# Seams of two sparse layers: six blocks on the unnormalised input, half blocks around the last attention values, output products handed over branch by branch

### Which function is being tuned?

```python
def hybrid_layer(x, norm_g, w_in, ...):            # twice
    h = rmsnorm(x, norm_g)
    proj = h @ w_in
    # proj: nsa_q, nsa_kv, nsa_g, pool_in, conv_in, fox_qkv, fox_f, gate_in, merge_in
    o_nsa, o_pool, o_conv, o_fox = ...             # four branches, each T x 256
    acc = None
    for i, o in enumerate((o_nsa, o_pool, o_conv, o_fox)):
        branch = (o * jax.nn.silu(gates[:, :, i])) @ w_branch[i]
        term = jax.nn.sigmoid(merge[:, :, i]) * branch
        acc = term if acc is None else acc + term
    return x + acc @ w_out
```

### What does the change do?

- The first two blocks of the second quad of a layer also run on `T_HI`, `T_LO`; VectorE scales their results by `TOKENS` (the value block into `VT_FIRST`, the gate block into `FZ`, to which ScalarE then adds the bias in place). The norm's split of `H` is written out with these scalings between its steps, and ScalarE rounds the two weights within it.
- In layer 1 the first two blocks are taken in two parts of the input (steps 0 to 5 of both, then 6 and 7 of both), the norm's sums come after both, the spread in the middle of the third block, and nine filler products go.
- Block 32 of the forty is cut into halves around the last `turn`, and the last `values` come after it.
- The output products count each branch in `branch_done`, VectorE multiplies a branch as soon as it is there; in the first output block branch 1, which needs the bank of the last sigmoid, comes last.

```diff
--- before.py
+++ after.py
@@ -244,7 +244,7 @@
         KS_LO, KW_LO = short("ks_lo", "score_parts", 0), short("kw_lo", "score_parts", 1)
         NQ_SUM, KS_SUM, KW_SUM, FL_LO, F_ROW = U[:, 0:2, :], U[:, 2, :], U[:, 3, :], U[:, 4, :], U[:, 6, :]
         FL_HI = short("gate_sum_hi", "u_region", 5)
-        VT = [RB[:, 6, :], RB[:, 7, :]]
+        VT, VT_FIRST = [RB[:, 6, :], RB[:, 7, :]], RB[:, 17, :]
         FQ_HI, FK_HI = ([short(f"f{n}_hi{i}", "work_region", o + i) for i in range(2)] for n, o in (("q", 5), ("k", 7)))
         FQ_LO, FK_LO = ([short(f"f{n}_lo{i}", "score_parts", o + i) for i in range(2)] for n, o in (("q", 2), ("k", 4)))
         FV = WB[:, 9:11, :]
@@ -328,6 +328,7 @@
             sem("at_scores"), sem("at_max"), sem("at_exp"), sem("at_probs"), sem("at_turned"),
             sem("at_copied"), sem("at_pv"), sem("at_out"))
         silu_done, sig_ready = sem("silu_done"), sem("sig_ready")
+        branch_done, fz_ready = sem("branch_done"), sem("fz_ready")
 
 
         def bank_free(pe, quad, s):
@@ -550,6 +551,7 @@
 
 
         FILL = 32
+        BRANCHES = [(0, 2, 3, 1)] + [(0, 1, 2, 3)] * (KT - 1)
         GROUPS = [[("slc", 0), ("win", 0), ("fox", 0)], [("slc", 1), ("win", 1)], [("fox", 1), ("cmp", 0), ("cmp", 1)],
                   [("slc", 2), ("cmp", 2)], [("win", 2), ("cmp", 3)], [("fox", 2)], [("slc", 3)], [("win", 3)], [("fox", 3)]]
         SLOTS_TAKEN = [3, 2, 2, 2, 2, 1, 2, 1, 1]
@@ -902,39 +904,25 @@
                         mm = norm_terms(pe, k, k == 0, k == KT - 1, TT, SQ)
                     mm.then_inc(ms_ready, 1)
                 else:
-                    pe.wait_ge(w_lo[0], q0 + 1)
-                    for k in range(KT):
-                        pe.wait_ge(lo_ready, SL * L + S_L2 + S_T + (k + 1))
-                        if k == KT - 2:
-                            norm_sums(pe, L + 7, L + 6)
-                        scaled_terms(0, k)
-                    pe.wait_ge(w_lo[1], q0 + 1)
-                    for k in range(KT):
-                        if k == KT // 2:
-                            norm_spread(pe, L + 7)
-                        scaled_terms(1, k)
+                    for part in (range(0, KT - 2), range(KT - 2, KT)):
+                        for s in range(2):
+                            if part[0] == 0:
+                                pe.wait_ge(w_lo[s], q0 + 1)
+                            for k in part:
+                                pe.wait_ge(lo_ready, SL * L + S_L2 + S_T + (k + 1))
+                                scaled_terms(s, k)
+                    norm_sums(pe, L + 7, L + 6)
                 pe.wait_ge(w_lo[2], q0 + 1)
                 for k in range(KT):
-                    if L == 0 and k == KT // 2:
+                    if k == KT // 2:
                         norm_spread(pe, L + 7)
                     scaled_terms(2, k)
                 pe.wait_ge(w_lo[3], q0 + 1)
                 for k in range(KT):
                     scaled_terms(3, k)
-                if L:
-                    idle_products(pe, 9)
-                pe.wait_ge(evac_done[0], q0 + 1)
-                gemm(pe, q0 + 1, 0, H_HI, H_LO, T, SL * L + (S_L2 + S_H), own_bank=True)
-
-                pe.wait_ge(w_lo[1], q0 + 2)
-                pe.wait_ge(evac_done[1], q0 + 1)
-                (w_h, w_l) = W_MAIN[0][1], W_MAIN[1][1]
-                terms = ((w_h, H_HI), (w_h, H_LO), (w_l, H_HI))
-                for k in range(KT):
-                    for n, (w, h) in enumerate(terms):
-                        mm = pe.matmul(bank[1][:, :], w[:, k, :], h[:, k, :], start=(k == 0 and n == 0),
-                                       stop=(k == KT - 1 and n == 2))
-                mm.then_inc(mm_done[1], 1)
+                for s in range(2):
+                    pe.wait_ge(evac_done[s], q0 + 1)
+                    gemm(pe, q0 + 1, s, T_HI, T_LO, own_bank=True)
 
                 for s in range(4):
                     pe.wait_ge(evac_done[s], q0 + 1)
@@ -942,10 +930,10 @@
                     mm = pe.matmul(bank[(2, 3, 5)[i]][:, :], CON[:, C_SWAP:C_SWAP + P], RAW[:, i, :],
                                    start=True, stop=True)
                 mm.then_inc(sw_ready, 1)
-                turn_values(pe, q0 + 1, 0, L * 3, VT[0], bank[6])
-                gemm(pe, q0 + 1, 2, H_HI, H_LO)
-
-                pe.wait_ge(evac_done[1], q0 + 2)
+                turn_values(pe, q0 + 1, 0, L * 3, VT_FIRST, bank[6])
+                gemm(pe, q0 + 1, 2, H_HI, H_LO, T, SL * L + (S_L2 + S_H))
+
+                pe.wait_ge(fz_ready, L + 1)
                 for t in range(TT):
                     mm = pe.transpose(bank[4][:, t * P:(t + 1) * P], FZ[:, t * P:(t + 1) * P], ident)
                 mm.then_inc(g_turned, 1)
@@ -1050,20 +1038,17 @@
 
                 for n in range(FILL + 1):
                     b = NB if n == FILL else STARTS[n] if n in STARTS else None
-                    if n < FILL:
-                        if b is not None:
-                            score(b)
-                        gemm(pe, q0 + (5 + n // 4), n % 4, H_HI, H_LO, part=range(0, KT // 2))
+                    if b is not None and b < NB:
+                        score(b)
+                    gemm(pe, q0 + (5 + n // 4), n % 4, H_HI, H_LO, part=range(0, KT // 2))
                     if b:
                         turn(b - 1)
-                    if n < FILL:
-                        gemm(pe, q0 + (5 + n // 4), n % 4, H_HI, H_LO, part=range(KT // 2, KT))
+                    gemm(pe, q0 + (5 + n // 4), n % 4, H_HI, H_LO, part=range(KT // 2, KT))
                     if b:
                         values(b - 1)
 
-                for n in range(FILL, 40):
+                for n in range(FILL + 1, 40):
                     gemm(pe, q0 + (5 + n // 4), n % 4, H_HI, H_LO)
-                pe.wait_ge(evac_done[3], q0 + 15)
                 pe.wait_ge(lo_ready, SL * L + (S_L2 + S_OBR + KT))
                 for ob in range(KT):
                     s, quad = ob % 4, q0 + (15 + ob // 4)
@@ -1071,14 +1056,16 @@
 
                     bank_free(pe, quad, s)
                     w_h, w_l = W_MAIN[0][s % 2], W_MAIN[1][s % 2]
-                    for i in range(NBR):
+                    for n, i in enumerate(BRANCHES[ob]):
+                        if ob == 0 and i == 1:
+                            pe.wait_ge(evac_done[3], q0 + 15)
                         for k in (2 * i, 2 * i + 1):
                             to = bank[4 * (ob % 2) + i][:, :]
                             pe.matmul(to, w_h[:, k, :], OBR_HI[:, k, :], start=(k == 2 * i), stop=False)
                             pe.matmul(to, w_h[:, k, :], OBR_LO[:, k, :], start=False, stop=False)
                             mm = pe.matmul(to, w_l[:, k, :], OBR_HI[:, k, :], start=False,
                                            stop=(k == 2 * i + 1))
-                    mm.then_inc(mm_done[s], 1)
+                        mm.then_inc(mm_done[s] if n == NBR - 1 else branch_done, 1)
                 both(pe, q0 + 17, ACC_HI, ACC_LO, SL * L + (S_L2 + S_ACC))
             norm_sums(pe, 9, 8)
             idle_products(pe, 8)
@@ -1529,23 +1516,18 @@
                 act.dma_start(R[:, 24 * T:32 * T], cmp_w1[L]).then_inc(w1_in, 16)
                 next_weight_hi(q0, 3)
                 for k in range(KT):
-                    if L == 0 and k == 2:
-                        weight_hi(act, q0 + 1, 0)
+                    if k in (1, 4):
+                        weight_hi(act, q0 + 1, k // 4)
                     round_hi(act, stages + S_H, k, H_HI[:, k, :], H[:, k, :])
-                if L > 0:
-                    weight_hi(act, q0 + 1, 0)
-                weight_hi(act, q0 + 1, 1)
 
                 def store(quad, s, dst, scale=1.0):
                     ahead(act, quad, s)
                     copy_out(act, quad, s, dst, scale)
 
-                store(q0 + 1, 0, VT[0])
-
+                ahead(act, q0 + 1, 0)
                 ahead(act, q0 + 1, 1)
-                act.wait_ge(mm_done[1], q0 + 2)
-                act.activation(FZ, bank[1][:, :], ACT.Identity,
-                               bias=LVEC[:, L_FBIAS:L_FBIAS + 1]).then_inc(evac_done[1], 1)
+                act.wait_ge(evac_done[1], q0 + 2)
+                act.activation(FZ, FZ, ACT.Identity, bias=LVEC[:, L_FBIAS:L_FBIAS + 1]).then_inc(fz_ready, 1)
                 act.drain()
                 act.activation(FL, FZ, ACT.Abs)
                 act.drain()
@@ -2180,18 +2162,25 @@
                 dve.tensor_copy(TOKENS, bank[7][:, :])
                 dve.drain()
 
-                def scaled_out(s):
-                    dve.wait_ge(mm_done[s], q0 + 1)
-                    dst = (RAW[:, 0, :], RAW[:, 1, :], RAW[:, 2, :], KCVC)[s]
-                    dve.scalar_tensor_tensor(dst, bank[s][:, :], 64 ** -0.5 if s < 2 else 1.0, TOKENS,
-                                             ALU.mult, ALU.mult).then_inc(evac_done[s], 1)
-
-                if L == 0:
-                    scaled_out(0)
-                    scaled_out(1)
```

(29 more changed lines are left out.)

### What does the profiler show before the change?

One profiled execution on the slowest core, in us unless ns is written; L12 is line 12 of the kernel. 1 busy time (PEld: TensorE's weight loads), 2 busy tenths in 40 slices (PEclk: granted clock), 3 DMA queues, 4 the chain that ended last, 5 costly groups with the idle time before them and its releaser, 6 DMA issues.

```text
span 2187.8 us, 30762 instructions
## 1 busy us (share of the span) xinstructions
PE 2119.2 (97%) x11049; PEld 1737.2 (79%) x11049; DVE 1150.8 (53%) x2127; ACT 997.3 (46%) x1910; POOL 794.5 (36%) x347
## 2 busy tenths in 40 slices
PE   5999999999999999999999999999999999999998
PEld 4788888788888888888888788787777788787876
DVE  5799999474541456442525734232285644232374
ACT  5758787762343442222223434443723434344631
POOL 2511101444464134444443433333334333333342
PEclk9999999999999999999999999999999999999999
DMA  3211212233243122222222222222223222222221
GB/s 143 90 65 53 65 64 63 97 125 97 96 142 109 31 86 77 96 96 96 96 96 101 87 87 78 68 78 72 82 89 128 87 87 78 77 69 77 78 96 58
DMA packets 51731, 189.38 MB, mean 87 GB/s; under 512 B 6564, under 2 KB 7204, under 8 KB 51108
## 3 DMA queue, kind: packets, MB, share of 16 engines
q1 hardware_dynamic: 48096, 175.13, 24.2%
q10 hardware_dynamic: 2452, 6.96, 0.8%
q0 software_dynamic: 1072, 5.77, 0.7%
HBM read 185.74 MB, written 2.10 MB: 86 GB/s over the span
## 4 chain that ended last, share of the span: by engine, by line
PE 80%; DVE 9%; ACT 3%; DVEq 3%; issue 2%; POOL 2%; DMA 1%; ACTq 0%; SPq 0%; POOLq 0%
PE bank L352 22%; PE bank L354 21%; PE bank L353 21%; PE bank L1013 2%; PE bank L1046 2%; PE bank L1027 1%; DVE wide_region L2371 1%; POOL weight_lo L384 1%; ACT wide_region L1132 1%; DVE wide_region L2374 1%; PE bank L421 1%; PE bank L697 1%; PE bank L633 1%; PE bank L651 1%; PE bank L883 1%
## 5 line engine op out<-in xcount | busy, mean ns | idle before, releaser
L384 POOL TENSOR_TENSOR weight_lo<-weight_slots,weight_hi 128x1024 fp32r<-128x1024 f32 x265 | 647.6, 2444 | 965.1 <-ACT weight_hi L378 955.7
L378 ACT ACTIVATE weight_hi<-weight_slots 128x1024 fp32r<-128x1024 f32 x254 | 268.9, 1059 | 794.6 <-PE bank L354 710.4
L352 PE MATMUL bank<-h_hi,weight_hi 128*128 128x512 f32 x1144 | 458.5, 401 | 2.2 <-issue 1.0
L353 PE MATMUL bank<-h_lo,weight_hi 128*128 128x512 f32 x1144 | 446.0, 390 | 0.0
L354 PE MATMUL bank<-h_hi,weight_lo 128*128 128x512 f32 x1136 | 443.0, 390 | 0.0
L352 PEld LDWEIGHTS bank<-h_hi,weight_hi 128*128 128x128 f32 x1144 | 214.7, 188 | 58.0 <-issue 12.7
L354 PEld LDWEIGHTS bank<-h_hi,weight_lo 128*128 128x128 f32 x1136 | 213.3, 188 | 45.6
L353 PEld LDWEIGHTS bank<-h_lo,weight_hi 128*128 128x128 f32 x1144 | 215.1, 188 | 41.5 <-issue 0.5
L384 POOL TENSOR_TENSOR head_weight_lo<-weight_slots,head_weight_hi 128x1024 fp32r<-128x1024 f32 x28 | 67.3, 2407 | 280.2 <-DVE v_region L1826 133.1
L352 PE MATMUL bank<-h_hi,head_weight_hi 128*128 128x512 f32 x336 | 139.0, 414 | 5.8 <-DVE h_lo L401 3.4
L354 PE MATMUL bank<-h_hi,head_weight_lo 128*128 128x512 f32 x336 | 132.0, 393 | 0.0
(11 more groups left out here) (516 smaller groups left out, 4389.8 us busy)
## 6 DMA issues: line engine op xcount, KB each, us to landing
weight_slots<-weights SPq DMA_DIRECT2D x328, 512.0 KB, 3.5
wide_region<-cmp_w ACTq DMA_DIRECT2D x2, 2048.0 KB, 9.1
v_region<-ssm_bc POOLq DMA_DIRECT2D x8, 256.0 KB, 4.0
residual<-x_in POOLq DMA_DIRECT2D x1, 2048.0 KB, 9.3
out<-normed SPq DMA_DIRECT2D x4, 512.0 KB, 2.7
residual<-x_in SPq DMA_DIRECT2D x2, 512.0 KB, 5.3
residual<-x_in ACTq DMA_DIRECT2D x2, 512.0 KB, 9.9
v_region<-mem_in POOLq DMA_DIRECT2D x1, 1024.0 KB, 5.1
```

The source lines that it names most:

```text
L352: pe.matmul(to, w_h[:, k, :], hi[:, k, 0:width], start=(k == 0), stop=False)
L353: pe.matmul(to, w_h[:, k, :], lo[:, k, 0:width], start=False, stop=False)
L378: act.activation(parts[0][s % 2], slot[s], ACT.Copy).then_inc(w_hi[s], 1)
L384: eng.tensor_tensor(parts[1][at], slot[s], parts[0][at].bitcast(F32), ALU.subtract).then_inc(w_lo[s], 1)
```

### What were the times without the change?

| | us |
|---|---|
| median of 3 runs (2190.57 to 2194.05) | 2191.2 |
| the profiled execution | 2189.63 |
| its span | 2187.8 |
| TensorE busy (97% of the span) | 2119.2 |
| VectorE busy (53%) | 1150.8 |
| ScalarE busy (46%) | 997.3 |
| GpSimd busy (36%) | 794.5 |

### Faster or slower?

The edit hardly moved the run time (+0.22%).

| | before | after |
|---|---|---|
| median us | 2190.66 (18 runs) | 2195.43 (18 runs) |
| profiled execution, span | 2187.8 | 2194.8 |
| mean granted clock of TensorE | 0.996 | 0.991 |
| TensorE busy, matmuls | 2119.2, 11049 | 2124.8, 11040 |

The ratio is 1.0022, with a 95% interval of 1.0014 to 1.0029: the changed kernel is 4.8 us slower, where 4.7 us faster was forecast.

The account below looks back on a forecast made before the run. TensorE, busy 97% of the span, bounds the kernel, so only its idle time at the sparse layers' seams can change: -6.4 - 3.7 - 4.1 + 7.6 + 2.0 = -4.6, from 2191.2 us; predicted 2186.5 us, range 2181 to 2191.

Parts of the forecast that it names:

- the old chain of ScalarE and GpSimd: Behind the last values: values 5.0 us later, TensorE stands some 4 us, block 34 starts 3.8 us later; +7.6 us, two layers.
- The six blocks on the unnormalised input: Start of each layer: 14.2 us before the swap products become 11.0, 3.2 us saved; -6.4 us together.
- The output products without the wait for the last sigmoid: Start of the output products: the first starts without the last sigmoid, 3.4 us of waits and the restart go; -3.7 us.
- the end of the output products: After the last product VectorE has one multiplication left, not four, 1.8 us less per layer; 4.1 us of waits go.
- Its own way to a slower kernel: Clock drops fully after both stalls, norm's spread makes TensorE wait, output products' gain halves; about 2193 us; slower 0.11.
- the clock: After the two block 34 stalls, products at 0.43 us instead of 0.23 may cost up to 1.6 us each; +2.0 together.

### Why the time went up instead of down

**The main cause** is the half blocks around the last values. With this part alone in the kernel before, the time rose from 2190.4 to 2201.1 us; with this part alone taken out of the changed kernel, it was 2182.4 us, 8.0 us faster than before. Counted from the first score, the copies behind the last values come 4.7 us later, and on ScalarE the pair's copies, a table load, SiLUs of 3.72 us and then the weight of block 34, two blocks on, and the sigmoid that frees its bank are queued behind them. GpSimd ended that weight's low part at 1552.2 us in layer 0, and TensorE, which had stood 3.99 us for it, began block 34 at 1552.28; in layer 1 it stood as long. That ScalarE's order is the mechanism was shown by moving only the SiLUs ahead of the last turned copy: the stand went, and the changed kernel took 2181.4 us, 9.0 us less than the kernel before.

**What the prediction had right.** It was not this stand that it missed: it moved the old chain of ScalarE and GpSimd by 5.0 us and forecast block 34 later by 3.8 us a layer; it was 3.35 us. (It had GpSimd end the old weight about 1.1 us ahead of its use; the trace of the kernel before has 1547.89 us and block 34 at 1549.22, so 1.3 us.) The six blocks on the unnormalised input were to bring the swap products, which follow the sixth block, 3.2 us forward in each layer, and brought 3.10 and 3.22. The output products without the wait for the last sigmoid were to save 3.7 us, and saved 1.85 us in each layer. Its forecast of 4.6 us less in all failed on three other terms, by the profiled executions: 3.8 us at the end of the output products, 3.4 us for a wait that it did not have, and 4.4 us of clock. Its own way to a slower kernel, 2193 us, had a wait for the norm's spread in it, which did not come: TensorE waits for nothing there.

**Where it failed, first: the end of the output products.** The prediction said that three multiplications fewer behind the last product shorten VectorE's tail by 1.8 us and that the 4.1 us of waits for `acc_lo`, the low part of the branches' sum that `acc @ w_out` needs, go. Nothing went: with the hand-over by branch alone the stand was 2.1 us in each of the two layers, as before. The step took VectorE to multiply the last block's first three branches before the last product ends. It does not: in the last output block TensorE's last product ended at 1630.25 us, and all four multiplications began at 1630.82, behind the last operation of the block before. And it took the tail to be a sum of VectorE's own operations. It is not. After a block's last product ScalarE rounds the next weight and GpSimd subtracts for 2.41 us, and VectorE's wide addition, whose operands all lie in SBUF, ends only behind that. In the kernel before, in the changed one and in one that left the wide addition out of six of the eight blocks, the last wide addition ended 1.08 to 1.09 us after GpSimd's end. The product that stands is moreover the one of the seventh step, and VectorE takes that step's low part only after all sums of the eighth block. Both could be read ahead: in the kernel before, the wide addition takes 1.59 to 2.04 us, and a subtraction of VectorE of the same width 1.22 us where GpSimd is idle. The multiplications, with one operand in a bank, run beside GpSimd at about 0.62 us each.

These are the last output block's rows in the changed kernel (ScalarE's weight begins when the last product has ended):

```profile
1630.35 1.06 ACT L379 ACTIVATE weight_hi<-weight_slots 128x1024 fp32r<-128x1024 f32 x1 [3.86 <-PE bank L1066]
...
1631.48 2.41 POOL L385 TENSOR_TENSOR weight_lo<-weight_slots,weight_hi 128x1024 fp32r<-128x1024 f32 x1 [3.03 <-ACT weight_hi L379]
...
1630.82 2.47 DVE L2363 TENSOR_TENSOR work_region<-work_region,bank 128x512 f32<-128x512 f32 x4
1633.39 1.59 DVE L2366 TENSOR_TENSOR work_region<-work_region 128x1024 f32<-128x1024 f32 x1
1635.05 0.69 DVE L2368 TENSOR_TENSOR u_region<-work_region 128x512 f32<-128x512 f32 x1
1635.66 1.47 DVE L402 TENSOR_TENSOR acc_lo<-u_region,acc_hi 128x512 fp32r<-128x512 f32 x2
```

VectorE's operations of one block start 5.4 us apart from block to block, as TensorE's blocks do. With 1.23 us for the wide addition they would come to 5.1 us, an estimate from these rows, and VectorE could draw ahead by 0.36 us a block. That GpSimd holds it back is read from the timelines; no run moved GpSimd's subtraction.

The lock is what the Trainium skill states (SBUF — State Buffer, section "SBUF: two separate sides"): a VectorE operation with two SBUF inputs and a GpSimd operation that reads SBUF share a port pair as an exclusive lock, and whichever starts first holds it for the whole instruction. This case's traces agree: an addition of 0.69 us took 2.82 us beside GpSimd's 2.40 us.

VectorE's and GpSimd's timelines of the changed kernel show it from both sides, in the first output blocks:

```profile
1593.41 3.06 POOL L385 TENSOR_TENSOR weight_lo<-weight_slots,weight_hi 128x1024 fp32r<-128x1024 f32 x1 [3.03 <-ACT weight_hi L379]
1598.85 2.40 POOL L385 TENSOR_TENSOR weight_lo<-weight_slots,weight_hi 128x1024 fp32r<-128x1024 f32 x1 [2.38 <-ACT weight_hi L379]
...
1592.99 1.23 DVE L2366 TENSOR_TENSOR wide_region<-wide_region 128x1024 f32<-128x1024 f32 x1
1594.29 2.72 DVE L2368 TENSOR_TENSOR u_region<-wide_region 128x512 f32<-128x512 f32 x1
...
1599.49 2.83 DVE L2366 TENSOR_TENSOR wide_region<-wide_region 128x1024 f32<-128x1024 f32 x1
```

In block 0 the wide addition is first and takes 1.23 us; GpSimd, begun within it, takes 3.06 us for 2.41. From then on VectorE waits for GpSimd in every block of this layer.

**Second: a wait that the prediction did not have.** Nothing was charged for VectorE at the start of a layer. Its scaling of the sixth block now stands ahead of the additions for the compressed keys, which began at 1217.2 us where they had begun at 1211.6, while the swap products came 2 us earlier. From there to the low part of the first fox query block VectorE works without a pause, and TensorE, which needs that bank, stood 1.7 us in each layer:

```profile
1217.21 1.01 DVE L2196 TENSOR_TENSOR wide_region<-work_region,wide_region 128x496 f32<-128x496 f32 x1
1218.14 3.11 DVE L2196 TENSOR_TENSOR attention_work<-work_region,wide_region 128x496 f32<-128x496 f32 x1
1221.17 1.89 DVE L2202 TENSOR_TENSOR wide_region<-wide_region,rope_tables 128x512 f32<-128x512 f32 x3
1223.13 1.89 DVE L2205 TENSOR_TENSOR wide_region<-bank,rope_tables 128x512 f32<-128x512 f32 x3
1225.11 1.29 DVE L2209 TENSOR_TENSOR u_region<-wide_region 128x512 f32<-128x512 f32 x2
1226.32 4.98 DVE L2212 TENSOR_TENSOR u_region<-wide_region 64x512 f32<-64x512 f32 x4
1231.33 1.52 DVE L2218 SCALAR_TENSOR_TENSOR fq_lo<-bank,fq_hi 128x512 fp32r<-128x512 f32 x2
```

The kernel before had 4.6 us of idle time within this chain, and that was its slack. The starts alone, in the kernel before, measured 2188.4 against 2190.9 us: 2.5 us less and not the forecast 6.4. Which engine gets the work that leaves TensorE's path was the question not asked.

**Third: the clock.** 2.0 us were forecast for half clock after the two new stands. The stretches there came in both layers, and one each after the stand for `acc_lo`, where the kernel before had none: 1.61 us each, 3.2 us together, beside 1.65 and 1.52 us behind block 34. That is 6.4 us in all. The profiled execution also had two more ahead of the sparse layers, which the change does not touch. What decides whether a stretch follows a stand stays open.

**The sum by what was measured**: -6.3 at the starts, +3.4 for the new wait, +6.7 at block 34, -3.7 for the first output product with +3.2 of clock in the same stage, -0.3 and +3.2 behind it give +6.2 us within the layers; with 1.1 us ahead of them and -0.3 behind it is the 7.0 us between the profiled executions, of which the medians show 4.8. The three parts measured by themselves, +10.8, -2.5 and -2.1, add up to +6.2, and the last two to -4.6, where they gave -8.0 together: the parts do not simply add. The number of stretches at half clock differs among these kernels' profiled executions; whether that is the whole difference was not tested.

Not tried, and so open: how much of the stand for `acc_lo` goes if the low part of the seventh step is taken before the eighth block's sums, or if GpSimd's subtraction there comes later.

### What carries over to other kernels?

Before a piece of TensorE's work is moved later to fill a wait, follow what hangs on its result on the engines that work in program order: here 0.8 us of wait was filled, and a queue of table load, SiLU and weight on ScalarE came out 4 us late; the repair was the order on ScalarE, not on TensorE. When blocks are taken off the path by handing their scaling to VectorE, add up VectorE's chain to the next bank that TensorE needs. A tail is shortened only by what ends it last: compare an operation's duration there with its shortest one elsewhere, and if it is longer, look for what another engine ran at that moment and when that ended.

### What did the hardware show that was not expected?

- The same stand of TensorE for `acc_lo`, 2.1 us long in all eight kernels and both layers, was followed by a stretch at half the granted clock in 10 of 16 cases: in none of two before the change, in both after it, in one of two with the starts alone. The stand of 4.0 us at block 34 was followed by one in 6 of 6. A stretch of the usual length cost 1.5 to 1.8 us, so single executions of one kernel differ by several us: in the changed kernel's 18 runs a mean granted clock of 0.993 goes with 2191.6 to 2195.1 us, and 0.990 with 2198.1 and 2199.4 us. The Trainium skill (TensorE: Matmul & The Clock Gate, section "What's actually happening") has two levels, 1.2 and 2.4 GHz; the rows agree, with products 0.43 us apart at the one and 0.23 us at the other.
- While GpSimd subtracted, an addition on VectorE with all operands in SBUF took 2.83 us in the changed kernel where it needs 1.23, and 2.82 where it needs 0.69 in the one with less of VectorE's work; GpSimd's own subtraction was stretched to 3.06 us from 2.41 when VectorE had begun first.
